# GpSimd's expert row requests in a two-block transformer kernel: six rows first, the rest behind the copy of the second head's key scores

## The chip, the cores and the metric

One Trainium2 chip, one program on 8 cores. Each core runs the same instructions on its own copy of the weights; the cores exchange nothing. The metric is the device time of the slowest core in microseconds.

## The reference, cut to what matters

Two transformer blocks on 256 tokens of width 1024, float32. The first has two kinds of attention and a gated FFN, the second has sliding-window and latent attention and then a PEER layer, at which the change is made:

```python
q = (xb @ w_query).reshape(tokens, 8, 2, 128)             # 8 heads, 2 halves
s = jnp.einsum('chpd,hpnd->chpn', q, sub_keys)            # 128 keys per half
top_s, top_i = lax.top_k(s, 16)
cand_s = all 16 x 16 sums of the two halves
best_s, pos = lax.top_k(cand_s, 16)
idx = 128 * first key + second key                        # 16 experts of 16384
g = jax.nn.softmax(best_s)
act = gelu(einsum('cd,chkd->chk', xb, expert_u[idx]))
out = einsum('chk,chkd->cd', g * act, expert_v[idx])
```

For each token and head 16 rows of 1024 floats are read from expert_u, and the same 16 of expert_v. The layer's output is gated and added, and a last RMS norm follows.

## The kernel before, in words

Everything up to the second block's attention keys is done by every core for all 256 tokens. From there each core owns 32 tokens. In the PEER layer the 128 partitions hold four groups of these 32 tokens, one for each group of two heads, so a core has two heads per partition ("first head" and "second head" below, `G_HEADS = 2`) and 32 picks (`PICKS`) per partition, 16 for each head.

The engines run their own instruction lists (`@block.gpsimd`, `@block.scalar` and so on) and meet in semaphores. Around the change:

- TensorE (lines 1184 to 1196), for each of the two heads: the query projection (L1050), folding of the four token groups (L1056), and 8 small matmuls that score the keys (L1194) and raise `keys_scored`. Then it turns the layer input (L1201). Then for each pick j it waits for v_landed and the weights and accumulates (L1211), raising `v_used`.
- ScalarE, for each head (lines 786 to 794): copies of the wide query (L788), of the query (L790) and of the key scores (L793), which raises `keys_set`. Then two copies of token_x (L797), the gate's exponential (L800), and a Gelu for each four picks (L803).
- VectorE: `find_experts(h, part)` (lines 1629 to 1677, some 25 short dependent instructions) finds eight experts of head h and raises `expert_set` (L1674). `find_experts(0, ..)` waits for `keys_set` 1, `find_experts(1, ..)` for `keys_set` 2. After all four calls and the gate it multiplies each fetched u row with token_x and sums (L1716), raising `dots_set`.
- GpSimd (lines 534 to 545) requests the rows. One request is an indirect DMA of 128 rows of 4 KB (one for each partition), 512 KB. It goes j = 0 to 43: the request for u row j, when j < 32, and from j = 12 (`U_AHEAD`) on the request for v row j - 12. It waits for `expert_set` before each eighth j, from j = 16 on for `dots_set` because the buffer for u has 16 slots, and for `v_used` because the one for v has 12.

Thus twenty requests (u rows 0 to 15, v rows 0 to 3) hang on the first head's experts alone. The twenty-first (u row 16) needs the second head's first experts and one finished dot product. Nothing else of the program uses a DMA queue in that time: the weights of the query projection and the keys are all in SBUF (`ring`, `late`) by then.

Of the kernel before, what the change touches and what calls it, by code (L numbers as in the profile page):

```python
# [59 lines left out]
G_HEADS = HEADS // GROUPS  # L60
# [46 lines left out]
U_SLOTS = 16  # L107
V_SLOTS = 12
U_AHEAD = 12
PICK_STEP = 4  # L110

EIGHT = 8
# [124 lines left out]
def build(nc, x_t, weights, weights_q, w_ada, cond_row, up_experts, down_experts, small, vectors, w_f, b_f, rel, ident_in, const1, const2, bias_line, out):  # L237

    ctx = ExitStack()
    with ctx:  # L240
# [159 lines left out]
        s = {n: ctx.enter_context(nc.semaphore(n)) for n in names}  # L400
# [70 lines left out]
        @block.sync  # L471
        def _(sp):

            sp.dma_start(ring[:, 0, :], weights[0]).then_inc(landed[0], 16)
            for q in range(4):
                sp.dma_start(resid[:, 2 * q:2 * q + 2, :], x_t[:, 2 * q:2 * q + 2, :]).then_inc(x_landed[q], 16)
            for t in range(1, RING):
                sp.dma_start(ring[:, t, :], weights[t]).then_inc(landed[t], 16)
            sp.dma_start(consts1[:, 0:FEW_ROWS], const1[:, 0:FEW_ROWS]).then_inc(s["consts_landed"], 16)
            sp.dma_start(ident[:, :], ident_in).then_inc(s["ident_landed"], 16)  # L480

            for t in range(RING, T_LATE):
                sp.wait_ge(s["tile_used"], t - RING + 1)
                if T_Q2 <= t < T_OUT2:
                    sp.dma_start(ring[:, t % RING, 0:WIDE_Q], weights_q[t - T_Q2]).then_inc(landed[t % RING], 16)
                else:
                    sp.dma_start(ring[:, t % RING, :], weights[t if t < T_Q2 else t - N_Q2]).then_inc(landed[t % RING], 16)
            sp.wait_ge(s["result_set"], 1)
            sp.dma_start(out, result[:, :, :]).then_inc(s["out_stored"], 16)
            sp.wait_ge(s["out_stored"], 16)  # L490

        @block.gpsimd
        def _(pool):
            nc.gpsimd.memset(ones[:, :], 1.0).then_inc(s["ones_set"], 1)
            nc.gpsimd.memset(eps[:, :], EPS).then_inc(s["ones_set"], 1)  # L495
            pool.dma_start(rel_sb[0:BUCKETS, :], rel).then_inc(s["bias_in_landed"], 16)
            pool.dma_start(consts1[0:BUCKETS, FEW_ROWS:], const1[0:BUCKETS, FEW_ROWS:]).then_inc(s["bias_in_landed"], 16)
            pool.dma_start(cond[0:1, :], cond_row).then_inc(s["cond_landed"], 16)
            pool.dma_start(w_f_sb, w_f).then_inc(s["first_landed"], 16)
            pool.dma_start(bf_sb[0:HEADS, :], b_f).then_inc(s["first_landed"], 16)  # L500
            pool.wait_ge(s["bias_vec_set"], 2)
            pool.dma_start(bias_line, bias_vec[0:HEADS, :]).then_inc(s["bias_stored"], 16)
            for q in range(4):
                pool.wait_ge(x_landed[q], 16)
            for j in range(2):
                pool.dma_start(ada_slots[:, j, :], w_ada[j]).then_inc(ada_landed[j], 16)
            pool.wait_ge(s["bias_stored"], 16)
            for table, k0, nk, at in ((bias1, 0, P, BIAS_OWN[0]), (bias1, P, P, BIAS_PREV[0]), (bias1, 2 * P, META, BIAS_META1[0]),
                                      (bias0, 0, P, BIAS_OWN[0]), (bias0, P, META, BIAS_META0[0])):
                shifted = bass.AP(bias_line.tensor, bias_line.offset + at, [[1, P], [N_BIAS, HEADS], [1, nk]])  # L510
                pool.dma_start(table[:, :, k0:k0 + nk], shifted).then_inc(s["bias_tables_landed"], 16)

            def fetch_modulation(j):
                pool.wait_ge(s["ada_used"], j - 1)
                pool.dma_start(ada_slots[:, j % 2, :], w_ada[j]).then_inc(ada_landed[j % 2], 16)  # L515

            for j in range(2, N_ADA):
                if j == ADA_EARLY + 2:
                    pool.wait_ge(s["mixed_set"], len(units))
                    pool.dma_start(consts2[:, :], const2).then_inc(s["second_landed"], 16)  # L520
                    pool.dma_start(small_sb[:, :], small).then_inc(s["second_landed"], 16)
                fetch_modulation(j)


            pool.wait_ge(s["tile_used"], T_KV2)
            for i in range(N_LATE):
                pool.dma_start(late[:, i, :], weights[T_LATE - N_Q2 + i]).then_inc(late_landed[i // LATE_GROUP], 16)


            def fetch(rows_in, table, j, slots, arrived):  # L530
                pool.indirect_dma_start(out=rows_in[:, j % slots, :], out_offset=None, in_=table,  # L531
                                        in_offset=bass.IndirectOffsetOnAxis(ap=expert[:, j:j + 1], axis=0)).then_inc(arrived[j % slots], 16)

            for j in range(PICKS + U_AHEAD):
                if j < PICKS:
                    if j % EIGHT == 0:
                        pool.wait_ge(s["expert_set"], j // EIGHT + 1)
                    if j >= U_SLOTS:
                        pool.wait_ge(s["dots_set"], j - U_SLOTS + 1)
                    fetch(u_rows, up_experts, j, U_SLOTS, u_landed)  # L540
                i = j - U_AHEAD
                if i >= 0:
                    if i >= V_SLOTS:
                        pool.wait_ge(s["v_used"], i - V_SLOTS + 1)
                    fetch(v_rows, down_experts, i, V_SLOTS, v_landed)

        @block.scalar
        def _(act):
# [98 lines left out]
            for j in range(N_V1):  # L647
                act.wait_ge(s["v_turned"], j + 1)
                b = v_turn_bank(j)[:, 0:3 * P].rearrange("p (t n) -> p t n", n=P)
                for t, (_, n) in enumerate(TILE_COLS):  # L650
                    ins = nc.scalar.activation(v_nat[0:n, t, j * P:(j + 1) * P], b[0:n, t, :], ACT.Copy, scale=rstd_col[0:n, t:t + 1])
                ins.then_inc(s["proj_evacuated"], 1)

            def take_probs_t(u):
                act.wait_ge(s["probs_turned"], u + 1)
                if u >= 2:
                    act.wait_ge(s["attended"], u - 1)
                for t, _, kn in key_blocks(u):
                    ins = nc.scalar.activation(probs_t[u % 2][0:kn, t, :], bank[4 + t][0:kn, :], ACT.Copy)
                ins.then_inc(s["probs_t_set"], 1)  # L660
# [139 lines left out]
            nc.scalar.activation(gate[:, :], gate[:, :], ACT.Exp).then_inc(s["gate_exp_set"], 1)  # L800
            for j in range(0, PICKS, PICK_STEP):
                act.wait_ge(s["dots_set"], j + PICK_STEP)
                nc.scalar.activation(pick_w[:, j:j + PICK_STEP], dots[:, j:j + PICK_STEP], ACT.Gelu).then_inc(s["gelu_set"], 1)  # L803

# [6 lines left out]
        def _(pe):  # L811
# [393 lines left out]
            for j in range(PICKS):  # L1205
                if j % PICK_STEP == 0:
                    pe.wait_ge(s["weighted_set"], j // PICK_STEP + 1)
                pe.wait_ge(v_landed[j % V_SLOTS], 16 * (j // V_SLOTS + 1))
# [12 lines left out]
        def _(dve):  # L1221
# [481 lines left out]
            def weigh(j):  # L1703
                picks = slice(j, j + PICK_STEP)
                dve.wait_ge(s["gelu_set"], j // PICK_STEP + 1)
                step(nc.vector.tensor_tensor(pick_w[:, picks], pick_w[:, picks], gate[:, picks], ALU.mult))
                settle()
                shape = [P, PICK_STEP, OWN]
                nc.vector.tensor_tensor(weighted[:, picks, :], cst2("same_token").unsqueeze(1).broadcast_to(shape),  # L1709
                                        pick_w[:, picks].unsqueeze(2).broadcast_to(shape), ALU.mult).then_inc(s["weighted_set"], 1)  # L1710
# [96 lines left out]
```

## Time and profile before

| | us |
|---|---|
| median of 3 timed runs | 575.13 |
| lowest and highest of the 3 | 571.13, 576.38 |
| profiled execution, span of the slowest core (core 7) | 572.8 |
| profiled execution, span of the fastest core (core 4) | 558.4 |

The profiled execution is one more execution than the three timed. Its page gives no time of its own beside the span; what lies around the span is in the timed numbers alone. Each core's times count from its own first instruction. In the profile PE is TensorE, DVE is VectorE, ACT is ScalarE, POOL is GpSimd. Busy shares of core 7 over the span: PE 84%, DVE 60%, ACT 36%, POOL 19%.

A timeline row is: start, duration, engine, line and operation, written tile and read tiles, and in brackets how long the engine was idle before it and what released it. "remote" there, or "another core or an unknown queue" in the chain, means that no recorded event of this core's engines and data queues ended the wait. In a row of stretches the columns are busy time (and count) of PE, PE weight loads, DVE, ACT and POOL, then the granted clock, the mean busy share of the 16 DMA engines, and what these moved.

### The profile page before, as it was taken

What the parts mean: (1) busy time and instruction counts of PE and PEld (TensorE: products, weight loads), DVE (VectorE), ACT (ScalarE), POOL (GpSimd) and SP (SyncE); (2) the same over time, 40 slices, a digit from 0 to 9 for tenths busy, and PEclk for the clock granted to TensorE, in tenths of its full rate; (3) what the DMA queues carried; (4) which work ended last, traced back from release to release, by engine and by line L of the source; (5) the groups of instructions that cost most, each with busy time, mean ns of one, the idle gap of its engine ahead of it and who ended that gap; (6) DMA issues with size and microseconds to landing.
All of it is one profiled execution on the core that took longest, in us unless ns stands there. A gap on an engine that the chain in (4) does not pass through costs nothing.

```text
span 572.8 us, 8327 instructions; the slowest of 8 cores (558.4 to 572.8 us)
## 1 busy us (share of the span) xinstructions
PE 478.7 (84%) x3338; PEld 370.7 (65%) x3338; DVE 343.4 (60%) x706; ACT 207.0 (36%) x380; POOL 107.0 (19%) x143
## 2 busy tenths in 40 slices
PE   7798998999989999999999999799896100585685
PEld 2698985689579999999999998476334100111122
DVE  0768788754577877779775655944226129963402
ACT  3733339865464444444454343513211001000100
POOL 2301010000000111111110013100002722775800
PEclk9799999999999999999999999999598555878997
DMA  8999961047238999999998777967062993999980
GB/s 238 284 277 292 294 214 48 2 166 228 73 92 269 289 302 306 292 301 305 311 298 267 275 242 236 329 184 262 1 220 71 326 284 112 291 326 320 320 292 15
DMA packets 37030, 132.51 MB, mean 231 GB/s; under 512 B 4392, under 2 KB 4776, under 8 KB 36832
## 3 DMA queue, kind: packets, MB, share of 16 engines
q0 software_dynamic: 18848, 69.58, 38.1%
q1 hardware_dynamic: 18000, 62.35, 34.6%
q8 instruction: 26, 0.43, 0.3%
q10 hardware_dynamic: 144, 0.06, 0.1%
q14 instruction: 12, 0.10, 0.1%
HBM read 131.81 MB, written 0.16 MB: 230 GB/s over the span
## 4 chain that ended last, share of the span: by engine, by line
PE 62%; DVE 11%; DMA 8%; POOL 7%; another core or an unknown queue 5%; ACT 4%; issue 3%; DVEq 0%; POOLq 0%; ACTq 0%
PE psum L861 11%; PE psum L863 11%; PE psum L862 11%; PE psum L1017 4%; PE psum L1018 4%; PE psum L1019 4%; POOL v_rows L531 3%; DMA v_rows<-down_experts,expert 3%; POOL u_rows L531 3%; DMA ada_slots<-w_ada 3%; PE psum L1050 3%; PE psum L962 2%; PE psum L1211 2%; PE psum L828 2%
## 5 line engine op out<-in xcount | busy, mean ns | idle before, releaser
L861 PE MATMUL psum<-x_high,w_high 128*128 128x256 f32 (+1 forms) x592 | 169.3, 286 | 8.7 <-DVE x_low L1292 3.4
L862 PE MATMUL psum<-x_low,w_high 128*128 128x256 f32 (+1 forms) x592 | 167.6, 283 | 0.0
L863 PE MATMUL psum<-x_high,ring_low 128*128 128x256 f32 (+1 forms) x592 | 167.6, 283 | 0.0
L1244 DVE TENSOR_TENSOR ring_low<-ring,w_high 128x1024 fp32r<-128x1024 f32 x96 | 117.0, 1220 | 38.1 <-ACT w_high L591 38.0
L591 ACT ACTIVATE w_high<-ring 128x1024 fp32r<-128x1024 f32 x96 | 101.2, 1055 | 67.4 <-PE psum L863 37.2
L861 PEld LDWEIGHTS psum<-x_high,w_high 128*128 128x128 f32 x592 | 112.4, 190 | 14.3 <-issue 11.0
L863 PEld LDWEIGHTS psum<-x_high,ring_low 128*128 128x128 f32 x592 | 112.6, 190 | 0.0
L862 PEld LDWEIGHTS psum<-x_low,w_high 128*128 128x128 f32 x592 | 112.0, 189 | 0.1
L1211 PE MATMUL psum<-v_rows,weighted 128*32 128x512 f32 x128 | 54.2, 709 | 62.8 <-DVE weighted L1709 42.0
L1211 PEld LDWEIGHTS psum<-v_rows,weighted 128*32 128x32 f32 x128 | 11.0, 122 | 105.5 <-issue 47.6
L515 POOL DMA_DIRECT2D ada_slots<-w_ada x46 | 24.4, 530 | 254.4 <-DVE modv L1275 254.4
L1275 DVE CUSTOM_DVE_ANT_0 ada_slots<-ada_slots,cond 128x1024 f32<-128x1024 f32 x48 | 58.6, 1221 | 21.5 <-DMA ada_slots<-w_ada 21.4
L531 POOL DMA_INDIRECT u_rows<-up_experts,expert x32 | 32.4, 1013 | 106.3 <-DVE expert L1674 79.3
L1017 PE MATMUL psum<-ffn_high,w_high 128*128 128x256 f32 x176 | 50.6, 287 | 0.6 <-DVE silu_sb L1442 0.6
L1019 PE MATMUL psum<-ffn_high,ring_low 128*128 128x256 f32 x176 | 50.1, 285 | 0.0
L1018 PE MATMUL psum<-ffn_low,w_high 128*128 128x256 f32 x176 | 50.1, 285 | 0.0
L1716 DVE CUSTOM_DVE_ANT_0 u_rows<-u_rows,token_x 128x1024 f32<-128x1024 f32 x32 | 38.4, 1239 | 19.1 <-issue 12.1
L531 POOL DMA_INDIRECT v_rows<-down_experts,expert x32 | 33.6, 1051 | 14.0 <-issue 7.3
L1017 PEld LDWEIGHTS psum<-ffn_high,w_high 128*128 128x128 f32 x176 | 33.6, 191 | 0.8 <-DVE silu_sb L1442 0.8
L1018 PEld LDWEIGHTS psum<-ffn_low,w_high 128*128 128x128 f32 x176 | 33.8, 192 | 0.1
L1019 PEld LDWEIGHTS psum<-ffn_high,ring_low 128*128 128x128 f32 x176 | 33.7, 192 | 0.0
L819 PE MATMUL psum<-ones 128*128 128x512 f32 x56 | 30.8, 683 | 1.0 <-POOL eps L495 1.0
(250 smaller groups left out, 498.8 us busy)
## 6 DMA issues: line engine op xcount, KB each, us to landing
ring<-weights SPq DMA_DIRECT2D x110, 512.0 KB, 6.1
ada_slots<-w_ada POOLq DMA_DIRECT2D x48, 512.0 KB, 6.4
late<-weights POOLq DMA_DIRECT2D x12, 512.0 KB, 9.9
ring<-weights_q SPq DMA_DIRECT2D x8, 384.0 KB, 3.5
bias<-bias_line POOLq DMA_DIRECT2D x3, 512.0 KB, 12.3
small_sb<-small POOLq DMA_DIRECT2D x1, 1536.0 KB, 10.2
resid<-x_t SPq DMA_DIRECT2D x4, 272.0 KB, 8.2
consts<-const POOLq DMA_DIRECT2D x1, 860.0 KB, 4.7
```

Source lines behind the costliest of these rows:

```text
L531: pool.indirect_dma_start(out=rows_in[:, j % slots, :], out_offset=None, in_=table, in_offset=bass.IndirectOffsetOnAxis(ap=expert[:, j:j + ...
L591: nc.scalar.activation(w_high[:, u % HIGHS, :], ring[:, u % RING, :], ACT.Copy).then_inc(s["high_set"], 1)
L861: nc.tensor.matmul(b[:, 0:n], cut_cols(high, c), xh, start=(c == 0), stop=False)
L862: nc.tensor.matmul(b[:, 0:n], cut_cols(high, c), xl, start=False, stop=False)
L863: ins = nc.tensor.matmul(b[:, 0:n], cut_cols(low, c), xh, start=False, stop=(c == DC - 1))
L1017: nc.tensor.matmul(b[:, 0:N2], high, ffn_high[:, f, :], start=(f == 0), stop=False)
L1018: nc.tensor.matmul(b[:, 0:N2], high, ffn_low[:, f, :], start=False, stop=False)
L1019: ins = nc.tensor.matmul(b[:, 0:N2], low, ffn_high[:, f, :], start=False, stop=(f == FC - 1))
L1211: ins = nc.tensor.matmul(acc_banks[half][rows, :], weighted[:, j, :], v_rows[:, j % V_SLOTS, 512 * half:512 * (half + 1)], start=(j < GROU ...
L1244: nc.vector.tensor_tensor(ring_low[:, u % RING, :], ring[:, u % RING, :], w_high[:, u % HIGHS, :].bitcast(F32), ALU.subtract).then_inc(s[" ...
L1275: nc.vector.tensor_tensor_reduce(w, w, cond[:, :], 1.0, 0.0, ALU.mult, ALU.add, modv[:, j:j + 1]).then_inc(s["ada_used"], 1)
L1716: nc.vector.tensor_tensor_reduce(row, row, token_x[:, :], 1.0, 0.0, ALU.mult, ALU.add, dots[:, j:j + 1]).then_inc(s["dots_set"], 1)
```

## The change

After six requests GpSimd waits for `keys_set` 2, that is until ScalarE has copied the key scores of the second head, and then goes on as before. The order and number of the requests are the same.

```diff
+U_EARLY = 6
...
                 if j < PICKS:
                     if j % EIGHT == 0:
                         pool.wait_ge(s["expert_set"], j // EIGHT + 1)
+                    if j == U_EARLY:
+                        pool.wait_ge(s["keys_set"], G_HEADS)
                     if j >= U_SLOTS:
                         pool.wait_ge(s["dots_set"], j - U_SLOTS + 1)
                     fetch(u_rows, up_experts, j, U_SLOTS, u_landed)
```

## Rows read from the trace of the kernel before

**Rows 1.** Cores: first to last instruction, mean granted TensorE clock

```profile
core 1: 570.4 us, clock 0.938
...
core 5: 567.7 us, clock 0.928
core 6: 572.6 us, clock 0.934
core 7: 572.8 us, clock 0.917
```

**Rows 2.** Chain that ended last, core 7, 438 to 482 us: start, us, what

```profile
443.64 24.46 another core or an unknown queue
...
468.12 0.40 ACT keys_s L793
```

**Rows 3.** Core 7, timeline of TensorE: second head's key scores; columns: start, us, line, operation

```profile
443.78 0.90 PE L1194 MATMUL psum<-late,query 128*32 128x128 f32 x16 [1.79 <-ACT query L790]
```

**Rows 4.** Core 7, timeline of ScalarE: gate exponential

```profile
478.89 0.23 ACT L800 ACTIVATE gate<-gate 128x32 f32<-128x32 f32 x1 [9.42 <-DVE gate L1677]
```

**Rows 5.** Core 7, timeline of GpSimd: row requests one, seven and twenty-one

```profile
438.80 1.01 POOL L531 DMA_INDIRECT u_rows<-up_experts,expert  x1 [79.28 <-DVE expert L1674]
...
446.14 0.94 POOL L531 DMA_INDIRECT u_rows<-up_experts,expert  x1 [0.27 <-issue]
...
481.71 1.17 POOL L531 DMA_INDIRECT u_rows<-up_experts,expert  x1 [18.92 <-DVE dots L1716]
```

**Rows 6.** Core 7 in 10 us stretches; last three columns: TensorE clock, DMA share, GB/s

```profile
440.00:450.00 10.00, 4.74 (x40) 3.90 (x40) 5.76 (x27) 0.39 (x1) 7.76 (x9) 0.70 0.90 311
450.00:460.00 10.00, 0.00 (x0) 0.00 (x0) 0.00 (x0) 0.00 (x0) 7.84 (x9) 0.50 0.98 311
...
470.00:480.00 10.00, 0.00 (x0) 0.00 (x0) 8.88 (x46) 1.09 (x2) 0.00 (x0) 0.50 0.43 150
480.00:490.00 10.00, 1.45 (x8) 0.45 (x12) 9.96 (x19) 0.83 (x3) 6.67 (x7) 0.50 0.62 168
```

**Rows 7.** Core 6, timeline of ScalarE: copy of the second head's key scores

```profile
456.70 0.39 ACT L793 ACTIVATE keys_s<-psum 128x256 f32<-128x256 f32 x1 [9.46 <-remote]
```

**Rows 8.** Core 5, timeline of ScalarE: the same copy, the second token_x copy, gate exponential

```profile
451.68 0.39 ACT L793 ACTIVATE keys_s<-psum 128x256 f32<-128x256 f32 x1 [2.79 <-remote]
...
464.87 0.60 ACT L797 ACTIVATE token_x<-psum 128x512 f32<-128x512 f32 x1 [8.16 <-remote]
479.04 0.23 ACT L800 ACTIVATE gate<-gate 128x32 f32<-128x32 f32 x1 [13.57 <-DVE gate L1677]
```

**Rows 9.** Core 3, timeline of ScalarE: the same copy

```profile
443.79 0.39 ACT L793 ACTIVATE keys_s<-psum 128x256 f32<-128x256 f32 x1 [1.01 <-PE psum L1194]
```

**Rows 10.** Core 6, timeline of GpSimd: row requests one and seven

```profile
443.73 1.01 POOL L531 DMA_INDIRECT u_rows<-up_experts,expert  x1 [80.25 <-DVE expert L1674]
...
451.29 0.94 POOL L531 DMA_INDIRECT u_rows<-up_experts,expert  x1 [0.30 <-issue]
```

**Rows 11.** Core 5, timeline of GpSimd: row requests one and seven

```profile
446.02 1.01 POOL L531 DMA_INDIRECT u_rows<-up_experts,expert  x1 [79.56 <-DVE expert L1674]
...
453.36 0.94 POOL L531 DMA_INDIRECT u_rows<-up_experts,expert  x1 [0.27 <-issue]
```

**Rows 12.** Core 3, timeline of GpSimd: row request seven

```profile
446.78 0.94 POOL L531 DMA_INDIRECT u_rows<-up_experts,expert  x1 [0.27 <-issue]
```

**Rows 13.** Core 1, timeline of GpSimd: row request one

```profile
445.20 1.01 POOL L531 DMA_INDIRECT u_rows<-up_experts,expert  x1 [80.07 <-DVE expert L1674]
```

**Rows 14.** Core 6 in 10 us stretches

```profile
470.00:480.00 10.00, 0.00 (x0) 0.00 (x0) 7.71 (x30) 2.11 (x3) 0.45 (x1) 0.50 0.88 341
480.00:490.00 10.00, 3.67 (x16) 0.66 (x16) 9.97 (x19) 0.41 (x2) 8.47 (x6) 0.52 0.66 182
```

**Rows 15.** Core 5 in a 10 us stretch

```profile
480.00:490.00 10.00, 1.30 (x8) 0.45 (x12) 9.97 (x19) 0.96 (x3) 6.53 (x7) 0.50 0.84 252
```

**Rows 16.** Page, DMA queues: packets, MB, share

```profile
q8 instruction: 26, 0.43, 0.3%
```

## The prediction

> **What bounds the kernel now.** I read the cores first. Core 7 ends last at 572.8 us, core 6 at 572.6, core 1 at 570.4, core 5 at 567.7 [rows 1]. So whatever helps core 7 alone stops being seen after 0.2 us, and whatever helps cores 6 and 7 alone stops after 2.4 us, at core 1.
>
> Then the chain that ended last, of core 7. It has one foreign piece in the PEER layer: 24.46 us in which ScalarE did nothing before it copied the second head's key scores at 468.12 [rows 2]. Its input had been ready since 443.78 + 0.90 = 444.68 on TensorE [rows 3], and its queue holds nothing else there. From the end of that copy (468.51) to the gate exponential at 478.89 [rows 4] VectorE searches the second head's experts, 10.4 us, and only then come the dot products that free u buffers. GpSimd meanwhile requested its twenty rows from 438.80 on, one each (446.14 - 438.80) / 6 = 1.22 us, and then sat idle for 18.92 us until 481.71 [rows 5]. The DMA engines were still full at first (share 0.98 at 450 to 460) and then ran dry: shares 0.43 and 0.62 in the stretches from 470 and 480 [rows 6], that is 5.7 + 3.8 = 9.5 us of transfer time lost.
>
> What sets the end is therefore the stream of 64 rows. One row is 0.524 MB, at 311 GB/s [rows 6] 1.69 us, against 1.22 us to request one. Measured from the first request to the core's end, less the lost transfer time, three cores agree: core 7 takes 572.8 - 438.8 - 9.5 = 124.5 us; core 6, 572.6 - 443.73 = 128.9, less 1.2 + 3.4 = 4.6 lost [rows 10, 14], 124.3; core 1, with no stall, 570.4 - 445.2 = 125.2 [rows 13]. Core 5 needs less, 567.7 - 446.02 - 1.6 = 120.1 [rows 11, 15], and I don't know why. So a core's end is: first request + about 124.4 + idle time of its DMA engines. A stall of ScalarE costs only what it makes the stream run dry.
>
> **The change part by part.** It removes no instruction and no byte. It adds one semaphore wait on GpSimd before the seventh request. Queued behind it are requests 7 to 64; who waits for them are the dot products and, in the end, TensorE's accumulation.
>
> Where the copy is early the wait costs nothing, a check within the requests' 1.22 us rhythm. The tightest of the cores that would not wait is core 5: copy ended 451.68 + 0.39 = 452.07 [rows 8], seventh request at 453.36 [rows 11], 1.3 us to spare. Cores 0 to 4 have twice that or more: core 3, the tightest of them, has 444.18 [rows 9] against 446.78 [rows 12], 2.6 us. In cores 0 to 5 nothing changes, so core 1 still ends at 570.4, core 5 at 567.7.
>
> The wait acts in two cores, 6 (copy ended 457.09 [rows 7], seventh request 451.29 [rows 10]) and 7 (468.51 against 446.14). What it can do there is take load off the DMA engines. My reading is that ScalarE's foreign wait is caused by its own core's flood of row packets: core 7's lies within DMA shares of 0.9 and above, and cores 5 and 6 show the same release ("remote") for the same copy while their rows stream [rows 7, 8]. If so, six rows are a backlog that ends soon.
>
> Core 7: from its first request to data is 2.2 us (share 0.90 in the stretch from 440 means 1.0 us empty, so data from 441.0) [rows 6]. Six rows take 6 x 1.69 = 10.1 us, until 451.1. The trace has no such stall with six rows in flight, so bounds: at best ScalarE copies before GpSimd even gets to the wait, idle 0, end 438.8 + 124.5 = 563.3; at worst it isn't helped at all, copy ends at 468.51, data again 2.2 later at 470.7, idle 19.6, end 582.9. I take the drain itself as the release: copy done at 451.5, data at 453.7, idle 2.6, end 565.9. Rows 7 to 20 then keep the engines busy for 14 x 1.69 = 23.7 us to 477.4; with 10.4 us for the search, the gate is at 461.9 and the twenty-first request follows without a gap, so the 9.5 us are gone.
>
> Core 6: data from 445.9, drained at 456.0. The copy comes between then and its old time, 457.09; idle 2.6 to 3.3 us. Its old 4.6 us are saved as long as the gate isn't later than before. End 443.73 + 124.3 + 2.6 to 3.3 = 570.6 to 571.3; I take 571.0. (Not below: 568.0 with no idle; not helped but also not worse, 572.6.)
>
> The last core is then core 6 at 571.0, just above core 1 at 570.4: the span falls by 1.8 us. The median of the runs, 575.13, is 2.3 above the profiled span, which holds an execution's surroundings and its luck; with the same 2.3 the forecast is 573.3 us.
>
> The instruction queue moved 26 packets of 0.43 MB together, 16.5 KB each [rows 16]: this core does reload its programs by DMA while rows stream. The Trainium skill ("Runtime: NRT & Kernel Launch", Instruction fetch mechanics) says that an engine's instruction memory is refilled in 16 KiB blocks over a queue of its own while the current block runs, so that the cost is mostly hidden; the size agrees with the trace, and if it is this queue that holds ScalarE, the 24.46 us speak against the hiding. Another page ("DMA: Bandwidth & Descriptors", SWDGE vs HWDGE vs iDMA) has each DMA engine take turns between its queues; by that rule the refill would never stand behind the rows' backlog, and by both together a shorter backlog would free nobody. That is the first rival.
>
> **The rivals.**
>
> *The stall is not made by this core's backlog.* Then core 7's copy still ends at 468.51, and now the stream stands still from 451.1 to 470.7: end 582.9, 10.1 above before, time 585.2. For it: the stall outlasts by far what was queued when it began (at 444.7 five requests, two of them already moved, some 5 us of work). The cores whose foreign waits I show, 5, 6 and 7, are all on one die. Against it: its timing within the high DMA shares. It decides from the point at which the idle time exceeds 9.5 us, a copy that ends after 458.4; slower by over 1% from 464.2 on.
>
> *The stall moves behind the wait.* The flood returns as soon as the wait ends, and in core 5, where the copy was early, the second token_x copy waited another 8.16 us for nothing recorded and the gate came 479.04 - 452.07 = 27.0 us after the copy [rows 8], not 10.4. With 27.0 in core 7 the gate is at 478.5 and the stream idles again by some 6 us: 438.8 + 124.5 + 2.6 + 6.1 = 572.0. Core 6, with its old 4.6 us kept and 3.0 added, ends at 443.73 + 124.3 + 7.6 = 575.6: time 577.9. For it: cores 5 and 6 do just this. Against: a backlog that starts from nothing, and the gain in time that the search has before row 21 is needed.
>
> *Every core drains as core 5 does.* If less disturbance lets all need 120.1 us, core 1 ends at 565.3, core 5 at 566.1 and core 6 at 443.73 + 120.1 + 2.6 = 566.4: time 568.7. Against it: nothing changes in core 1, which had no stall.
>
> That the wait never binds, as in cores 0 to 5, is a rival for single executions: then the time is as before, 575.
>
> **How the numbers follow.** The forecast, 573.3, gets 0.45; the moved stall (and an execution without a binding wait) 0.25, 575 to 578; the own cause of the stall 0.17, 585; the faster drain 0.13, 568.7. A measurement of this kernel tells from no change about 1%, 5.8 us: faster means under 569.4, slower over 580.9. The faster drain gives 0.13 and the forecast's low edge 0.01: 0.14. Slower is the first rival where the copy ends late enough, and the moved stall at its worst: 0.17. Within 1%: 0.69. The likeliest case alone spans 570 to 577. For 8 in 10 the range goes to 568 on the low side, at the faster drain, and to 583 on the other, which takes in a first rival that is eased a little.
>
> **What would show it.** Right: in a core with the stall, GpSimd's seventh request follows the end of the L793 copy, DMA shares dip for 2 to 3 us about 12 us after the first request and then stay near 1, the 18.92 us before the twenty-first request are gone or under 6, and the last core ends some 124 us after its first request. In cores whose copy is early, the seventh request stays 7.3 us behind the first. Wrong: an L793 copy that waits over 15 us with the DMA engines empty (first rival); foreign waits of VectorE or the token_x copies after the seventh request, with a long idle before the twenty-first (second). If a late first request alone orders the cores' ends, the wait was worth nothing.

## The result

20 timed runs of each kernel: before 573.64 us (median), with the change 571.62 us. The ratio is 0.9959, 95% interval 0.9939 to 0.9979: 0.4% faster, an interval that leaves out 1, but less than the 1% that a handful of runs can tell. Ratios here compare only executions in which both dies (cores 0 to 3 and 4 to 7) ran at full pace, and of the profiles below only that with 60 added ScalarE instructions shows one in which a die was slower than the other. Forecast were 1.8 us, measured are 2.0. The profiled execution of the changed kernel took 572.08 us, with a span of 570.3.

Cores of the changed kernel, span and granted clock; they answer to [rows 1]:

```profile
core 0: 570.3 us, clock 0.937
...
core 3: 570.2 us, clock 0.923
...
core 6: 570.0 us, clock 0.924
core 7: 564.0 us, clock 0.941
```

Core 0 now ends last, cores 3 and 6 within 0.3 us of it, and core 7, which had been last, at 564.0. The page's shares of the chain that ended last (core 0) have no unknown queue in them:

```profile
PE 60%; DMA 15%; DVE 9%; POOL 9%; issue 3%; ACT 3%; DVEq 0%; POOLq 0%; ACTq 0%
```

ScalarE in core 6, where the wait had its effect: the second head's key copy and the gate exponential.

```profile
455.55 0.39 ACT L796 ACTIVATE keys_s<-psum 128x256 f32<-128x256 f32 x1 [4.73 <-remote]
...
466.64 0.23 ACT L803 ACTIVATE gate<-gate 128x32 f32<-128x32 f32 x1 [9.73 <-issue]
```

GpSimd in the same core, requests one, seven and twenty-one, which answer to [rows 10]:

```profile
446.86 1.01 POOL L532 DMA_INDIRECT u_rows<-up_experts,expert  x1 [83.45 <-DVE expert L1677]
...
456.20 0.94 POOL L532 DMA_INDIRECT u_rows<-up_experts,expert  x1 [2.07 <-ACT keys_s L796]
...
478.21 1.99 POOL L532 DMA_INDIRECT u_rows<-up_experts,expert  x1 [0.30 <-issue]
```

And the stretch in which the wait falls; as in [rows 6] the last two numbers are DMA share and GB/s:

```profile
450.00:460.00 10.00, 1.76 (x25) 1.29 (x24) 7.55 (x37) 1.75 (x4) 6.10 (x8) 0.78 0.96 278
```

In this core the copy still waits 4.73 us for nothing recorded, but no longer 9.46 [rows 7]. The seventh request follows it, 9.3 us behind the first in place of 7.6. The engines don't run dry (share 0.96). The gate comes 466.64 - 455.94 = 10.7 us after the copy, and row 21 follows row 20 without a gap. Core 7 is the other picture. Its ScalarE, with the second token_x copy between:

```profile
444.41 0.38 ACT L796 ACTIVATE keys_s<-psum 128x256 f32<-128x256 f32 x1 [4.89 <-remote]
...
456.25 0.60 ACT L800 ACTIVATE token_x<-psum 128x512 f32<-128x512 f32 x1 [6.76 <-remote]
470.07 0.23 ACT L803 ACTIVATE gate<-gate 128x32 f32<-128x32 f32 x1 [13.22 <-DVE gate L1680]
```

its GpSimd:

```profile
436.69 1.01 POOL L532 DMA_INDIRECT u_rows<-up_experts,expert  x1 [74.12 <-DVE expert L1677]
...
445.06 0.94 POOL L532 DMA_INDIRECT u_rows<-up_experts,expert  x1 [1.30 <-issue]
...
472.88 1.18 POOL L532 DMA_INDIRECT u_rows<-up_experts,expert  x1 [11.18 <-DVE dots L1719]
```

and two of its stretches:

```profile
440.00:450.00 10.00, 2.67 (x24) 1.89 (x16) 6.74 (x34) 0.98 (x2) 6.81 (x9) 0.67 0.98 351
...
470.00:480.00 10.00, 0.28 (x4) 0.23 (x8) 9.60 (x21) 1.72 (x3) 5.77 (x6) 0.50 0.59 180
```

Here the copy was late too, ended at 444.79, and the seventh request went out right behind it, only 8.4 us after the first. Then the token_x copies and VectorE's search waited again for nothing recorded; the gate came 25.3 us after the copy, GpSimd sat for 11.18 us before row 21, and the share fell to 0.59. It didn't show in the time because this core had made its first request at 436.69, the earliest of all.

The eight cores of the changed kernel. "Copy late" is the start of the second key copy less the end of the scores on TensorE, "search" is from the end of that copy to the gate; "lost" is DMA idle time in the 90 us from 2.5 us after the first request, from the shares of 10 us stretches.

| core | first request | seventh behind it | copy late | search | lost | end less first request |
|---|---|---|---|---|---|---|
| 0 | 443.28 | 7.7 | 0.1 | 13.1 | 2.0 | 127.0 |
| 1 | 440.27 | 7.3 | 0.1 | 12.5 | 2.4 | 127.7 |
| 2 | 443.81 | 7.6 | 0.1 | 12.9 | 1.2 | 124.1 |
| 3 | 445.74 | 7.3 | 0.1 | 12.5 | 1.6 | 124.5 |
| 4 | 445.23 | 7.6 | 0.7 | 18.8 | 1.6 | 122.2 |
| 5 | 440.82 | 9.6 | 4.8 | 10.9 | 2.3 | 122.8 |
| 6 | 446.86 | 9.3 | 3.9 | 10.7 | 1.1 | 123.1 |
| 7 | 436.69 | 8.4 | 3.6 | 25.3 | 5.2 | 127.3 |

(In the cores without a stall a search takes 12.5 to 13.3 us, before and after the change, when the copy is on time, since VectorE is then still with the first head; when the copy is late, it takes 10.4 to 10.9.) The die whose cores have late copies or slow searches, here cores 4 to 7, is called the disturbed die below.

### The profile page after: what moved, and what is told of

It reads as the page before. It is cut to its first block, busy times and chain, and to the rows that moved or that the text cites. A ratio compares the mean times of both kernels' runs of the same rounds, so it can differ in the third digit from the quotient of the medians.

```text
span 570.3 us, 8327 instructions; the slowest of 8 cores (563.6 to 570.3 us)
## 1 busy us (share of the span) xinstructions
PE 488.2 (86%) x3338; PEld 371.6 (65%) x3338; DVE 342.8 (60%) x706; ACT 207.2 (36%) x380; POOL 115.8 (20%) x143
## 4 chain that ended last, share of the span: by engine, by line
PE 60%; DMA 15%; DVE 9%; POOL 9%; issue 3%; ACT 3%; DVEq 0%; POOLq 0%; ACTq 0%
PE psum L864 11%; PE psum L866 11%; PE psum L865 11%; DMA v_rows<-down_experts,expert 7%; POOL u_rows L532 5%; PE psum L1020 4%; PE psum L1021 4%; PE psum L1022 4%; POOL v_rows L532 4%; DMA ada_slots<-w_ada 3%; PE psum L1214 2%; PE psum L965 2%; PE psum L831 2%; DMA consts<-const 2%; DMA ring<-weights 2%
## 5 line engine op out<-in xcount | busy, mean ns | idle before, releaser
L1214 PE MATMUL psum<-v_rows,weighted 128*32 128x512 f32 x128 | 63.2, 668 | 48.9 <-DMA v_rows<-down_experts,expert 48.7
L1214 PEld LDWEIGHTS psum<-v_rows,weighted 128*32 128x32 f32 x128 | 12.4, 117 | 99.2 <-issue 64.2
L516 POOL DMA_DIRECT2D ada_slots<-w_ada x46 | 24.4, 530 | 256.0 <-DVE modv L1278 256.0
L532 POOL DMA_INDIRECT u_rows<-up_experts,expert x32 | 35.9, 1122 | 89.3 <-DVE expert L1677 79.9
L532 POOL DMA_INDIRECT v_rows<-down_experts,expert x32 | 38.9, 1217 | 16.4 <-PE psum L1214 8.4
## 6 DMA issues: line engine op xcount, KB each, us to landing
late<-weights POOLq DMA_DIRECT2D x12, 512.0 KB, 13.1
```

Source lines behind the costliest of these rows:

```text
L1214: ins = nc.tensor.matmul(acc_banks[half][rows, :], weighted[:, j, :], v_rows[:, j % V_SLOTS, 512 * half:512 * (half + 1)], start=(j < GROU ...
```

## The experiments

**Is it the wait, and does it have to bind?** The same instruction, waiting for a copy that is always done:

```diff
-                        pool.wait_ge(s["keys_set"], G_HEADS)
+                        pool.wait_ge(s["keys_set"], 1)
```

> The seventh request waits for the copy of the first head's key scores, which is always done by then, so the wait never binds. Theory (the backlog of row packets stretches the stall, and the binding wait cuts it): as the kernel before, ratio 0.998 to 1.002, and in the profile at least one core whose second key copy starts over 5 us after the scores with the seventh request still 7.3 to 7.6 us behind the first. Rival (the gain of the change comes from the instruction itself, or from a shifted GpSimd program): ratio about 0.996, as with the change.

Measured: ratio 1.0039 (0.9993 to 1.0086), so no gain; the middle lies above the expected 0.998 to 1.002, the interval takes it in. On this chip cores 0 to 3 were the disturbed ones, and all four had late copies (5.3, 2.0, 2.1, 3.6 us) and slow searches (21.3, 27.0, 24.4, 25.5 us). Core 0, key copy and gate:

```profile
454.50 0.39 ACT L796 ACTIVATE keys_s<-psum 128x256 f32<-128x256 f32 x1 [6.07 <-remote]
...
476.19 0.23 ACT L803 ACTIVATE gate<-gate 128x32 f32<-128x32 f32 x1 [8.47 <-DVE gate L1680]
```

The instruction alone is worth nothing; what the change gives comes from binding.

**No rows before the copy.**

```diff
-U_EARLY = 6
+U_EARLY = 0
```

> No row is requested before the second head's key scores are copied, so no row packet is in flight then. Theory: no core's copy starts more than 0.5 us after its scores (before: 1.5, 8.6 and 23.4 us on cores 5 to 7; after: 4.8, 3.9 and 3.6). The stream starts some 4.6 us later than now in every core (copy ended 444.18 against a first request at 439.44 in core 3), less what the search then has in hand: ratio 1.003 to 1.008 to the kernel before. Rival (the late copy has another cause than this core's rows): late copies of 3 us or more remain on some of cores 4 to 7, and the ratio is over 1.01.

Measured: ratio 1.0104 (1.0069 to 1.0138). No copy on any of the eight cores was later than 0.1 us, and every search took 12.7 to 13.0. Core 3, key copy:

```profile
449.10 0.39 ACT L796 ACTIVATE keys_s<-psum 128x256 f32<-128x256 f32 x1 [0.89 <-PE psum L1197]
```

and its first request:

```profile
450.33 1.02 POOL L532 DMA_INDIRECT u_rows<-up_experts,expert  x1 [88.30 <-ACT keys_s L796]
```

The row requests ahead of the copy, this core's or its neighbours', are what makes copies late: without them none is. The time was mis-sized, above the expected 1.003 to 1.008. The first request now comes 1.2 us after the copy's start, where before the copy came 4.1 to 4.4 us behind the first request on an undisturbed core: 5.3 to 5.6 us, or about 0.95%, and no search gave anything of it back.

**A wait through the whole search.**

```diff
-                        pool.wait_ge(s["keys_set"], G_HEADS)
+                        pool.wait_ge(s["expert_set"], 2 * G_HEADS)
```

> After six requests GpSimd waits until the whole search of the second head is over, not only for its key scores. Theory: the six rows are in after about 12.3 us, the search then runs with no packets in flight, so the gate comes 10 to 13 us after the copy in every core (before: up to 27.0; after: 25.3 in core 7), and row 21 is requested without a gap behind row 20. In cores without a stall the DMA engines stand idle from 12.3 us after the first request to 17.3 + 2.2, about 7 us: ratio 1.006 to 1.014 to the kernel before. Rival (the slow search on cores 4 to 7 isn't caused by this core's rows): gates 18 us or more after the copy remain, ratio over 1.015.

Measured: ratio 1.0166 (1.0114 to 1.0218). In cores 0 to 3 the copies were late by 3.0 to 4.4 us, and all four searches took 10.4. GpSimd of core 0, requests one and seven:

```profile
436.36 1.01 POOL L532 DMA_INDIRECT u_rows<-up_experts,expert  x1 [77.26 <-DVE expert L1677]
...
455.83 0.93 POOL L532 DMA_INDIRECT u_rows<-up_experts,expert  x1 [12.22 <-DVE expert L1677]
```

The seventh came 19.5 us behind the first, and 8.2 to 13.6 us of transfer time were lost, so the loss is above what was expected. The theory's part holds: no search was slow on either die. On cores 0 to 3 the copies came 8.5 to 9.0 us after the first request, before the six rows can be in (12.3 us by the prediction's estimate); what had stopped by then were the requests.

**Four rows in flight, no wait for the copy.** The change's wait is taken out, and

```diff
+            asked = []
+
             def fetch(rows_in, table, j, slots, arrived):
+                if 4 <= len(asked) < U_SLOTS + V_SLOTS // 3:
+                    pool.wait_ge(*asked[-4])
+                asked.append((arrived[j % slots], 16 * (j // slots + 1)))
```

> No wait for the copy; instead each of the first twenty requests waits until the fourth before it has landed, so the DMA engines stay busy but at most four rows are in flight. Theory A (the backlog, that is the number of rows queued, holds up the other engines): late copies and slow searches shrink to under 3 us each and under 15 us, the engines' share stays above 0.9, ratio 0.990 to 0.997. Theory B (any busy stream of row packets does it, however short the queue): late copies and searches on cores 4 to 7 stay as long as before (8 us and more, 20 us and more in some core), ratio 0.998 or above. Rival C (four rows don't fill the 2.2 us from request to data): DMA share under 0.9 in the stretches up to row 20 on cores 0 to 3 as well, ratio above 1.002.

Measured: ratio 1.0004 (0.9964 to 1.0044). Copies on cores 0 to 3 late by 3.5, 1.9, 3.9 and 5.1 us, searches 10.5, 11.6, 10.4 and 10.4, with the rows streaming all the time; lost 2.1 to 4.6 us on all cores. Core 0, key copy and gate:

```profile
452.47 0.39 ACT L799 ACTIVATE keys_s<-psum 128x256 f32<-128x256 f32 x1 [4.34 <-remote]
...
463.33 0.23 ACT L806 ACTIVATE gate<-gate 128x32 f32<-128x32 f32 x1 [9.02 <-DVE gate L1683]
```

So a busy stream alone doesn't make searches slow; copies that are late by a few us it does make. What this saved, the thinner stream presumably lost: neither A nor B nor C as they were put. The limit changes two things at once: fewer rows are in flight, and GpSimd pauses between its requests (on cores 0 to 3 by up to 2.6 us, from the sixth on). This run doesn't tell the two apart.

**What is held up?** In the kernel before, between the second head's query copy and its key copy:

```diff
+                for k in range(60 * half):
+                    nc.scalar.activation(wide_out[:, 4 * k:4 * k + 4], vec[:, 0:4], ACT.Copy)
```

> The kernel before, with 60 activations of 128x4 on ScalarE between the second head's query copy and its key copy. They wait for no semaphore and write columns of a tile that is no longer read; a small one of this engine takes 0.20 us (the Gelu of 128x4), so they last some 12 us from 4 us after the first row request, wholly within the flood. The second head's key copy comes that much later, and the core's end by some us. If the foreign waits are semaphores that arrive late: the 60 run in their rhythm on every core, 12 to 14 us, and only instructions with a wait come late. If they are instructions that this engine isn't able to start or to finish while rows stream, whatever they wait for: on the die that shows late copies the 60 take 20 us or more with gaps of 1 us and above between them, on the other die 12 to 14 us.

Only one profile is read here. ScalarE of core 0, on the disturbed die (a row merges what ran without a gap):

```profile
442.31 2.83 ACT L793 ACTIVATE wide_out<-vec 128x4 f32<-128x4 f32 x26
445.65 0.30 ACT L793 ACTIVATE wide_out<-vec 128x4 f32<-128x4 f32 x2 [0.51 <-issue]
447.06 0.30 ACT L793 ACTIVATE wide_out<-vec 128x4 f32<-128x4 f32 x2 [1.11 <-issue]
447.79 0.21 ACT L793 ACTIVATE wide_out<-vec 128x4 f32<-128x4 f32 x1 [0.42 <-issue]
...
459.07 0.21 ACT L793 ACTIVATE wide_out<-vec 128x4 f32<-128x4 f32 x1 [1.18 <-issue]
460.47 0.21 ACT L793 ACTIVATE wide_out<-vec 128x4 f32<-128x4 f32 x1 [1.19 <-issue]
...
466.79 1.16 ACT L793 ACTIVATE wide_out<-vec 128x4 f32<-128x4 f32 x11 [0.51 <-issue]
```

the last of its first twenty requests on GpSimd:

```profile
462.14 0.93 POOL L531 DMA_INDIRECT v_rows<-down_experts,expert  x1 [0.30 <-issue]
```

and ScalarE of core 4, on the other die:

```profile
436.30 5.80 ACT L793 ACTIVATE wide_out<-vec 128x4 f32<-128x4 f32 x60
```

On cores 4 to 7 the 60 took 5.8 us, one each 0.1 us (I had reckoned with 0.2). On core 0 they took 442.31 to 467.95, 25.6 us: the first 26 ran as on core 4, then one or two started every 0.7 or 1.4 us (once 2.1), and the last 11 ran freely again. The other three cores of that die show the same, with the first 25 to 27 and the last 7 to 10 free. These instructions wait for no semaphore, so it isn't late semaphores. The engine isn't able to start or to finish its instructions. On the four cores it ran freely again 3.5 to 5.1 us after the end of the twentieth request (core 0: 466.79 against 463.07), with the DMA engines still full (share 0.98 from 467 to 471).

**The form of the request.** The same 60, with each indirect request replaced by a plain one of the same size on GpSimd:

```diff
-                pool.indirect_dma_start(out=rows_in[:, j % slots, :], out_offset=None, in_=table,
-                                        in_offset=bass.IndirectOffsetOnAxis(ap=expert[:, j:j + 1], axis=0)).then_inc(arrived[j % slots], 16)
+                pool.dma_start(rows_in[:, j % slots, :], table[j * P:(j + 1) * P, :]).then_inc(arrived[j % slots], 16)
```

> The kernel with the 60 probing activations; each indirect row request on GpSimd is replaced by a plain one of the same 128 x 4 KB (rows 128j to 128j+127 of the table), so the experts that were found aren't the ones that are read. If it is the indirect form that holds up the other engines, the 60 run in about 6 us on all eight cores (5.80 us on the undisturbed die with indirect requests). If it is the traffic of rows, one die's cores again show gaps of 0.5 and 1.2 us between them and 20 us or more in all.

and with the whole loop of requests moved to SyncE as well (`sp.` in place of `pool.`, ahead of the wait for `result_set`):

> The same plain row requests with the same waits, issued by SyncE over its hardware queue in place of GpSimd and its software queue; the rows read are again 128j to 128j+127. If descriptors written by GpSimd are what holds up the engines, the 60 run in about 6 us on all cores. If it is the packets of rows on the DMA engines, whoever asked for them, the gaps are there on one die. By my reading (traffic) the latter.

All eight cores of both kernels ran the 60 in 5.80 us. Core 4 with plain requests on GpSimd:

```profile
440.56 5.80 ACT L792 ACTIVATE wide_out<-vec 128x4 f32<-128x4 f32 x60
```

with its DMA engines as full (0.97) as with indirect ones, and its GpSimd below:

```profile
440.00:450.00 10.00, 2.82 (x27) 2.13 (x26) 7.12 (x36) 7.31 (x64) 7.31 (x15) 0.57 0.97 386
```

```profile
437.85 4.18 POOL L531 DMA_DIRECT2D u_rows<-up_experts  x8 [75.94 <-DVE expert L1675]
444.62 2.62 POOL L531 DMA_DIRECT2D u_rows<-up_experts  x5 [2.59 <-DVE expert L1675]
```

and core 4 with requests from SyncE, where the rows have moved from queue 0 to queue 1 (packets, MB, share):

```profile
444.17 5.80 ACT L792 ACTIVATE wide_out<-vec 128x4 f32<-128x4 f32 x60
```

```profile
q1 hardware_dynamic: 27216, 95.91, 53.7%
q0 software_dynamic: 9632, 36.02, 21.0%
```

The searches behind the 60 took 10.4 us on all eight cores too. On that chip cores 4 to 7 were the disturbed die: in the two kernels measured beside them that kept the indirect requests seven of these eight cores had a late copy or a slow search. My reading, traffic, falls. It is not the packets as such, not the queue that they come from, and not how many rows are waiting: with plain requests on GpSimd the median u row of core 4 landed 15.6 us after its request (430 to 480 us), against 14.4 in the kernel before. These two took 562.61 and 561.33 us in one run each, with the extra 60, against a median of 573.55 before; but they read rows in order and not those of the experts found, so their result is wrong and that is no offer. Three differences aren't told apart: the indirect form, the scattered addresses, and GpSimd's pace. A plain request occupies GpSimd for 0.5 us and not for 1.2, so it stood still for 2.6 to 3.4 us before the ninth, waiting for experts; with SyncE it requests no row at all. The same 60 with the indirect requests were not run on that chip.

**Fewer or better paced rows.** The changed kernel again:

> The changed kernel once more, beside the three others and on their chip: ratio 0.994 to 0.998 to the kernel before; late copies of 3 to 5 us on one die's cores, the seventh request right behind them, and a moved stall (gate over 18 us after the copy, a gap of several us before row 21) in one or two cores.

then with six in flight up to row 20, as in the diff above with 6 in place of 4 and the wait for the copy kept:

> The change, and from the seventh to the twentieth request at most six rows are in flight (each waits until the sixth before it has landed). Theory (the length of the backlog decides): late copies as with the change, 3 to 5 us; gate 10 to 14 us after the copy in every core, with no moved stall; transfer time lost under 3 us in the first 90 us of the stream, unlike with four in flight (2.1 to 4.6). Ratio 0.993 to 0.997. Rival (the ends are set by the latest core's first request and not by stalls): ratio 0.996 to 0.999, no better than the change.

and `U_EARLY = 3`:

> Three rows ahead of the wait in place of six. They take 3 x 1.69 us and are in about 7.3 us after the first request. Theory (what is queued is what holds up the copy): the copy starts at most 2 to 3 us late on any core, earlier than with six. On undisturbed cores the fourth request goes from 3.7 us to about 4.7 us behind the first, with rows still in flight, so nothing is lost. Ratio 0.992 to 0.997 to the kernel before, the moved stall as with six rows. Rival (late copies come from any stream of rows, however short): late by 3 to 5 us as with six, the stream then stands still for 1 to 4 us on those cores, ratio 0.998 to 1.003.

Ratios to the kernel before on that chip, from six runs of each: the change 0.9920 (0.9827 to 1.0012), six in flight 0.9897 (0.9848 to 0.9946), three rows 0.9917 (0.9858 to 0.9977). The intervals overlap throughout. Six in flight did not prevent slow searches: 20.5 us in core 1 and 24.0 in core 3, both with the seventh request 7.3 us behind the first. Three rows cut the lateness to 0.3 us or less on every core, better than the 2 to 3 us expected, with rows in flight; searches took up to 16.8. Core 1 of that kernel, key copy:

```profile
444.87 0.38 ACT L796 ACTIVATE keys_s<-psum 128x256 f32<-128x256 f32 x1 [0.89 <-PE psum L1197]
```

and requests one and seven:

```profile
439.13 1.01 POOL L532 DMA_INDIRECT u_rows<-up_experts,expert  x1 [77.04 <-DVE expert L1677]
...
449.14 0.94 POOL L532 DMA_INDIRECT u_rows<-up_experts,expert  x1 [0.27 <-issue]
```

The last two once more, on another chip:

> The change with at most six rows in flight up to row 20, a second time, for a narrower interval (first 0.9897, 0.9848 to 0.9946). If the first result was one chip's luck: within 0.003 of the changed kernel beside it. If fewer moved stalls are worth something: 0.003 to 0.006 below the changed kernel.

> The changed kernel a third time, as the partner of the run with six in flight: 0.993 to 0.998 to the kernel before.

Six in flight 0.9986 (0.9949 to 1.0024), the change 0.9967 (0.9928 to 1.0005): the first result of six in flight was not repeated. No variant is shown to be better than the change. The change itself came out at 0.9920 and 0.9967 when repeated, with intervals that just reach 1; that it is faster than the kernel before rests on its first 20 runs.

**What the three profiles of the change say together** (the changed kernel and its two repetitions, the four cores of the disturbed die in each). In eight of the twelve cores the seventh request came 9.2 to 9.7 us behind the first; their searches took 10.7 to 10.9 us. In the other four it came 7.6 to 8.4 us behind, and the searches took 18.8 to 25.4. With the wait that never binds all four searches were slow. So where GpSimd is held for some 2 us, the search that follows is clear. In three of the four others the copy came before the seventh request and the wait didn't bind at all (7.6 or 7.7 us, idle 0.30); in one, core 7 above, it bound for 1 us only.

**What the stalls end with.** Read together, the profiles show a pattern: the engines run freely again soon after GpSimd stops requesting rows, and before the rows are in. In the kernel before, the stall of core 7 that ended with the copy at 468.12 [rows 2] came behind this twentieth request:

```profile
461.85 0.94 POOL L531 DMA_INDIRECT v_rows<-down_experts,expert  x1 [0.27 <-issue]
```

and in core 7 of the changed kernel the twentieth request and the last late instruction of the search are

```profile
460.76 0.94 POOL L532 DMA_INDIRECT v_rows<-down_experts,expert  x1 [0.27 <-issue]
```

```profile
465.86 0.09 DVE L1630 MATCH_VALUE_LOAD cand<-best_v,cand 128x8 f32 x1 [1.82 <-remote]
```

That is 5.3 and 4.2 us after the request's end, in the second case with a DMA share of 1.00 from 462 to 466. In the kernels without a limit in flight (before, the change, the wait that never binds) nine slow searches on the disturbed die outlasted the twentieth request; in all nine the last late instruction began 3.5 to 5.2 us after its end. The nine copies for which the wait bound came 0.7 to 2.0 us after the end of the sixth. And with six in flight, the six cores of the disturbed dies whose copy didn't bind had 7, 8, 10, 12, 13 and 15 requests made before GpSimd first paused, and their searches took 12.6, 13.4, 15.6, 19.8, 20.5 and 24.0 us, in this order. This speaks for GpSimd's unbroken row of indirect requests as what holds the engines, and a pause in it, not an empty queue, as what frees them. It is read from runs made for other questions; no run was made to test it.

## Why the prediction was right, and where its steps missed

The sign, the size and "within 1%" came out; the time of 573.3 us was 1.7 too high, of which 1.5 is that the median of the kernel before fell from 575.13 in 3 runs to 573.64 in 20. By its steps:

- *A stall costs only what the stream runs dry.* Held: core 4 had an 18.8 us search, lost 1.6 us of transfer time, no more than cores without a stall (1.2 to 2.4), and ended 122.2 us after its first request, less than any of them.
- *The change acts only where the copy is late.* Held, but not "in cores 0 to 5 nothing changes": which cores are late changes between executions (core 5 was bound this time), and between chips it is the one die or the other. Here the wait bound in cores 5, 6 and 7.
- *The drain of the six rows is the release* (copy 12.3 us after the first request, 2.6 us idle). Wrong, and not in size alone. The bound copies came 8.9 us after the first request in core 5, 8.7 in core 6 and 7.7 in core 7, with rows still in flight and no dip in the shares. They came 0.7 to 1.9 us after the sixth request's end, so the release goes with the pause in the requests and not with the drain. The idle term is near 0.
- *First request + 124.4 us + idle.* The mis-sized term. The changed kernel has 122.2 to 127.7; cores 0 and 1, with no stall, 127.0 and 127.7 with 2.0 and 2.4 us lost. Counted as in the table and less the lost time, the kernel before had 122.6 to 123.4 in six cores, but 119.0 and 119.3 in cores 4 and 5; the changed kernel has 120.5 to 125.3. Why the cores differ stays open. That 571.0 for the last core was met by 570.3 is so partly luck: it wasn't core 6 with its idle term but three cores, 0, 3 and 6, that ended together. So the size of the gain, read from one profile whose late cores are others in the next, is in part luck too.
- *ScalarE's wait comes from its own core's backlog of packets.* Half right. With no row in flight nothing is late; but full plain streams hold up nobody, and stalls end while rows still stream. I had weighed a reload of instructions, and read from [rows 16] that the core reloads while rows stream. These rows count the whole span: of the 26 packets one falls in core 7 between 438 and 572 us, and it comes after 475. The DMA queues of core 7 of the kernel before, from 443 to 468.2 us, the time of the stall:

```profile
DMA packets 2147, 7.83 MB, mean 311 GB/s; under 512 B 236, under 2 KB 236, under 8 KB 2147
...
q0 software_dynamic: 2147, 7.83, 97.1%
```

  Packets of the row queue alone, 2147 of 2147. No instruction was being loaded in the stall, so the Trainium skill's sentence ("Runtime: NRT & Kernel Launch", Instruction fetch mechanics) that the refill is mostly hidden isn't contradicted by it, as I had held possible.
- *Rival 1, a stall that outlasts an empty stream, 585 us.* Not seen in any profile: the latest bound copy was 4.8 us late.
- *Rival 2, the stall moves behind the wait.* Real, but in one of the nine cores in which the wait bound: core 7 above, where it held GpSimd for only 1 us. In three more cores the wait didn't bind and the search was slow as before. Together they are presumably why the change takes away only a part.
- *Rival 3, 120 us for every core.* Not seen.

What stays open is the mechanism: what in the indirect requests, or in GpSimd's making them without a pause, holds ScalarE and VectorE, on one die only. Every stall here was seen in an execution recorded by the profiler; whether an unrecorded one has it isn't known. The Trainium skill ("NOTIFIC — Programmer's Manual", The design, and what it trades) says that a queue of event records can be set to hold its producer until there is space; an engine that runs 26 instructions freely and then one each 0.7 or 1.4 us would look like that, but no run here shows that it is, and the plain requests were recorded in the same way and held nobody.

## What to carry to other kernels

When an engine idles with its inputs ready and nothing recorded ends the wait, put instructions without any wait there: they tell at once whether a semaphore is late or the engine is held. Price a stall by what it starves, not by its length: here 24.5 us cost about 10, and 18.8 us cost nothing that can be seen. When an engine is held, look also at what another engine stopped doing shortly before it came free. And compare all cores: the end of the slowest is set by when each reaches the stage as much as by what happens in it, so a cure for one core is worth only the distance to the next.

## What the runs showed of the hardware that wasn't expected

- Beside a stream of indirect row requests (128 rows of 4 KB each), ScalarE instructions of 0.1 us that wait for nothing started one or two every 0.7 or 1.4 us on four cores of one die, and at full rate on the other four (one execution); beside plain requests of the same size and a like DMA share (0.95 and 0.98 while they ran, core 4), from GpSimd or SyncE, at full rate on all eight (one execution each).
- The hold ended 3.5 to 5.3 us after the last of twenty indirect requests, with the DMA engines still full (share 0.97 to 1.00 in the three cores looked at), and within 2.0 us of the last of six.
- Wherever it was seen, it was one die: cores 4 to 7 in the profiles of before, of the change and on the last chip, cores 0 to 3 in the others.
